# Order of the logit matmuls of two heads in the stick-breaking attention of a two-layer kernel

**Trace summary.** One profiled execution on the slowest core, in us unless ns is written; L12 is line 12 of the kernel. 1 busy time (PEld: TensorE's weight loads), 2 busy tenths in 40 slices (PEclk: granted clock), 3 DMA queues, 4 the chain that ended last, 5 costly groups with the idle time before them and its releaser, 6 DMA issues.

```text
span 2789.7 us, 33055 instructions
## 1 busy us (share of the span) xinstructions
PE 2676.7 (96%) x12560; PEld 2185.0 (78%) x12560; DVE 1536.8 (55%) x2296; ACT 796.0 (29%) x1359; POOL 226.3 (8%) x110
## 2 busy tenths in 40 slices
PE   8998989999999999989989999989899999999998
PEld 6776878888888887877777877767778888888886
DVE  6667464344443456553333476666657555656466
ACT  2244231111111114453333343442452211111122
POOL 6304200000000000012211121100000000000000
PEclk9997999999999999999999999989899999999999
DMA  3403113232222232321010000011102111111111
GB/s 117 33 8 121 31 53 91 75 92 85 79 79 87 88 111 27 54 90 34 25 33 25 23 16 23 16 31 60 46 26 66 53 45 45 52 38 53 37 53 68
DMA packets 198062, 152.93 MB, mean 55 GB/s; under 512 B 53944, under 2 KB 174272, under 8 KB 197952
## 3 DMA queue, kind: packets, MB, share of 16 engines
q1 hardware_dynamic: 179824, 120.74, 15.0%
q10 hardware_dynamic: 18128, 30.71, 4.3%
HBM read 143.04 MB, written 8.41 MB: 54 GB/s over the span
## 4 chain that ended last, share of the span: by engine, by line
PE 89%; DVE 6%; issue 2%; ACT 2%; DMA 1%; SPq 0%; DVEq 0%; ACTq 0%
PE pd L754 27%; PE pd L756 25%; PE pd L755 25%; PE pt L1329 1%; PE pt L1313 1%; PE pt L754 1%; PE pt L961 1%; PE pt L979 1%; PE pt L1331 1%; PE pt L774 1%; PE pt L756 1%; PE pt L755 1%; PE pt L982 1%; DVE tail L2390 1%; PE pd L1303 1%
## 5 line engine op out<-in xcount | busy, mean ns | idle before, releaser
L754 PE MATMUL pd<-actT_hi,st_hi 128*128 128x512 f32 x1872 | 758.7, 405 | 10.6 <-DVE st_lo L2226 8.2
L756 PE MATMUL pd<-actT_hi,st_lo 128*128 128x512 f32 x1872 | 740.4, 396 | 0.0
L755 PE MATMUL pd<-actT_lo,st_hi 128*128 128x512 f32 x1872 | 739.8, 395 | 0.0
L754 PEld LDWEIGHTS pd<-actT_hi,st_hi 128*128 128x128 f32 x1872 | 357.6, 191 | 92.3 <-issue 8.6
L756 PEld LDWEIGHTS pd<-actT_hi,st_lo 128*128 128x128 f32 x1872 | 357.6, 191 | 77.1
L755 PEld LDWEIGHTS pd<-actT_lo,st_hi 128*128 128x128 f32 x1872 | 358.3, 191 | 67.1
L754 PE MATMUL pd<-mv_hi,hid_hi 128*128 128x512 f32 x864 | 337.5, 391 | 3.2 <-DVE acc L2482 1.5
L755 PE MATMUL pd<-mv_lo,hid_hi 128*128 128x512 f32 x864 | 337.0, 390 | 0.0
L756 PE MATMUL pd<-mv_hi,hid_lo 128*128 128x512 f32 x864 | 336.9, 390 | 0.0
L1650 ACT ACTIVATE mv_hi<-raw 128x1024 fp32r<-128x1024 f32 x54 | 55.9, 1056 | 608.3 <-PE pd L756 477.9
L1499 ACT ACTIVATE evac<-pd 128x1024 f32<-128x1024 f32 x76 | 77.9, 1025 | 452.5 <-PE pd L756 452.5
(11 more groups left out here) (334 smaller groups left out, 3958.4 us busy)
## 6 DMA issues: line engine op xcount, KB each, us to landing
raw<-in_w_ff SPq DMA_DIRECT2D x64, 512.0 KB, 4.0
ada_raw<-in_w_ada ACTq DMA_DIRECT2D x64, 384.0 KB, 3.3
raw<-in_w_up SPq DMA_DIRECT2D x44, 512.0 KB, 3.8
raw<-in_w_in SPq DMA_DIRECT2D x30, 512.0 KB, 3.8
raw<-in_w_down SPq DMA_DIRECT2D x22, 512.0 KB, 3.5
acc<-in_x SPq DMA_DIRECT2D x16, 512.0 KB, 6.2
raw<-in_w_out SPq DMA_DIRECT2D x12, 512.0 KB, 3.5
raw<-in_w_ple_gate SPq DMA_DIRECT2D x8, 512.0 KB, 4.1
```

Of the source, the lines that this page charges most:

```text
L754: pe.matmul(out_ap, a_hi, b_hi, start=start, stop=False, skip_group_check=check)
L755: pe.matmul(out_ap, a_hi, b_lo, start=False, stop=False, skip_group_check=check)
L756: return pe.matmul(out_ap, a_lo, b_hi, start=False, stop=stop, skip_group_check=check)
```

**Starting point.**

| | us |
|---|---|
| median of the runs | 2801.21 |
| profiled execution, its own time | 2791.51 |
| its span | 2789.7 |
| TensorE matmuls busy | 2676.7 (96%) |
| VectorE busy | 1536.8 (55%) |
| ScalarE busy | 796.0 (29%) |
| GpSimd busy | 226.3 (8%) |
| TensorE's share of the chain that ended last | 89% |
| the stage of the change, 1593 to 1990 us | 397.0 |
| in it: TensorE, VectorE, ScalarE, GpSimd busy | 375.05, 273.94, 162.74, 37.53 |

**Task.**

```python
def stick_breaking_attention(q, k, v):
    ...
    for blk in range(s // SB_BLOCK):
        q_start = blk * SB_BLOCK
        k_end = q_start + SB_BLOCK
        logits = jnp.einsum("bqhd,bkhd->bhqk", q[:, q_start:k_end],
                            k[:, :k_end]).astype(jnp.float32) * scale
        strict = (q_start + jnp.arange(SB_BLOCK))[:, None] > jnp.arange(k_end)[None, :]
        log_beta = jax.nn.log_sigmoid(logits)
        log_keep = jnp.where(strict, jax.nn.log_sigmoid(-logits), 0.0)
        log_tail = lax.cumsum(log_keep, axis=3, reverse=True) - log_keep
        weights = jnp.where(strict, jnp.exp(log_beta + log_tail), 0.0).astype(v.dtype)
        outs.append(jnp.einsum("bhqk,bkhd->bqhd", weights, v[:, :k_end]))
```

**Change tried.** The steps of a pair are ordered by query block, chunk, head instead of query block, head, chunk. `scores3` now issues the logits of both heads of a query block and chunk in one call, head by head in turn for each of the three passes, into two banks. It is called at the end of every odd step instead of at the start of every step, and waits until both logits of the pair of steps before have been read. In odd steps the transposes of `turn3` stand ahead of the other work instead of behind it. Nothing is changed on the other engines but the order of the steps.

```diff
--- before.py
+++ after.py
@@ -405,7 +405,7 @@
             n_ += k
 
 
-        BSTEPS = [(hh, qt, c) for qt in range(8) for hh in range(2) for c in range(1 + (qt > 3))]
+        BSTEPS = [(hh, qt, c) for qt in range(8) for c in range(1 + (qt > 3)) for hh in range(2)]
         NB = len(BSTEPS)
         NS = 4 * NB
 
@@ -1288,21 +1288,27 @@
                               lambda: split_up_to(i, pp, 4), lambda: split_up_to(i, pp, 6),
                               before, lambda s: jobs2(i, pp + 1, PLAN_A[1][s]))
 
-            def scores3(z):
-                pair, hh, qt, c, nt, kt0 = stick_step(z)
+            def scores3(z0):
+
+                pair, _, qt, c, nt, kt0 = stick_step(z0)
                 (q_hi, q_lo), (k_hi, k_lo) = att2[pair % 2]["q"], att2[pair % 2]["k"]
-                if z >= 2:
-                    pe.wait_ge(b_stick, z - 1)
-                if z % NB == 0:
+                if z0:
+                    pe.wait_ge(b_stick, z0)
+                if z0 % NB == 0:
                     pe.wait_ge(jb_lo, 4 * NJ1 + NL2 * (4 + pair) + 4)
-                b, k0 = slice(64 * hh, 64 * hh + 64), kt0 * P
-                o = pd[:, 1, z % 2 * HB:z % 2 * HB + nt * P]
-                last = passes(o, q_hi[b, qt * P:(qt + 1) * P], q_lo[b, qt * P:(qt + 1) * P],
-                              k_hi[b, k0:k0 + nt * P], k_lo[b, k0:k0 + nt * P], True, c == 1, True)
+                k0 = kt0 * P
+                o = [pd[:, 1, hh * HB:hh * HB + nt * P] for hh in range(2)]
+                for n, (q, k) in enumerate(((q_hi, k_hi), (q_hi, k_lo), (q_lo, k_hi))):
+                    for hh in range(2):
+                        b = slice(64 * hh, 64 * hh + 64)
+                        last = pe.matmul(o[hh], q[b, qt * P:(qt + 1) * P], k[b, k0:k0 + nt * P], start=n == 0,
+                                         stop=n == 2 and c == 1, skip_group_check=True)
+                        if n == 2 and c == 1:
+                            last.then_inc(b_s, 1)
                 if c == 0:
-                    last = pe.matmul(o[:, (nt - 1) * P:nt * P], ident_r[:, :], drop_r[:, :], start=False, stop=True,
-                                     skip_group_check=True)
-                last.then_inc(b_s, 1)
+                    for hh in range(2):
+                        pe.matmul(o[hh][:, (nt - 1) * P:nt * P], ident_r[:, :], drop_r[:, :], start=False, stop=True,
+                                  skip_group_check=True).then_inc(b_s, 1)
 
             def turn3(z):
                 nt = stick_step(z)[4]
@@ -1385,16 +1391,18 @@
 
             scores3(0)
             for s in range(NS + 4):
-                if s + 1 < NS:
-                    scores3(s + 1)
                 if s >= 4:
                     outputs3(s - 4)
+                if s % 2 and 2 <= s < NS + 2:
+                    turn3(s - 2)
                 if s < 3 * NB:
                     jobs2(0, 5 + s // NB, PLAN_B[1][s % NB])
                 else:
                     beside3(s)
-                if 2 <= s < NS + 2:
+                if s % 2 == 0 and 2 <= s < NS + 2:
                     turn3(s - 2)
+                if s % 2 and s + 1 < NS:
+                    scores3(s + 1)
 
 
             def second_row(r):
```

**Estimate beforehand.** The prediction took TensorE to bound the stage: 22 us saved on full-width pairs and 6 on narrower ones, less 8 given back, a net of 20 us from 2801 to about 2780 us, range 2760 to 2801.

**After the run.** Run time went up by 0.77%.

Nine runs of the kernel after gave a median of 2822.84 us (2804.9 to 2826.6), nine of the kernel before 2799.36 us. The ratio is 1.0077, 95% interval 1.0061 to 1.0093: the change costs about 21.6 us (0.0077 x 2799).

The account below looks back on a forecast made before the run.

Parts of the forecast that it names:

- TensorE bounds the stage, so its time comes off the end: In the stage: matmuls cover 375 of TensorE's 397 us and nearly all listed waits are short, so time saved there counts.
- Two passes run side by side, a full-width pair takes 1.2 instead of 2.1 us: Full-width logits: passes of 64 partitions, issued in turn from the two halves, overlap; 24 such pairs save 22 us.
- Narrow pairs save 0.25 us, bound by weight loads: The 24 narrower pairs of logits: six weight loads bound a pair; about 0.25 us saved each, 6 us in all.
- The shorter slack gives 8 us back: Logits wait for the previous pair's second sigmoid, and the odd head's scan and product have about two steps: 8 us lost.
- 28 us are saved: TensorE's logits in the stage: 22 us from full-width pairs and 6 us from narrower ones, before anything is given back.
- The other side, 2839 us: No overlap, only 10 us saved, TensorE waits half a microsecond in each of 96 steps, 48 us; slower had chance 0.10.
- The net of 20 us: Whole kernel: 28 us saved in TensorE's logits less 8 us given back, from 2801 to about 2780 us.

**Why the prediction was wrong.**

The forecast was 2780 us (2760 to 2801) and faster; measured were 2823 us and slower by 0.77%.

The main cause: the change makes TensorE wait for output banks that ScalarE and VectorE empty too late. (An output bank is the bank in PSUM in which the product with v adds up one head's outputs for four query blocks; ScalarE's copy and VectorE's sum move it out, and only then may TensorE write it again.) With this copy and this sum moved ahead of the sigmoids and scans of their step, and nothing else, the changed kernel took 2769 us instead of 2823; TensorE's waits for the sum fell from 25.8 to 0.8 us, and the mean granted clock of the stage rose from 0.84 to 0.90. The change brings this wait about in two ways. The new order wants a bank back after two steps instead of three, the second head's in the middle of a pair and the first head's at a change of pair; the order alone, with logits issued as before, took 2818 us, and with the copies moved 2789. And the paired logits are issued at the end of a step, right ahead of the products that write the bank, while the copies stand in program order behind those logits' sigmoids; with the pair issued ahead of the filler work, the changed kernel took 2774 us.

Point by point:

- **TensorE bounds the stage, so its time comes off the end.** The first half held, the second did not. TensorE's busy time fell from 376 to 358 us, but its idle time rose from 22 to 59 us. TensorE stayed full only as long as the others kept up with it.
- **Two passes run side by side, a full-width pair takes 1.2 instead of 2.1 us.** Right: 1.19 against 2.10 us. The page "TensorE: Matmul & The Clock Gate" of the Trainium skill (Part 3, The mechanism) says that matmuls in different row groups of the array run at the same time, and that the engine pulls weight loads for a free row group ahead of running matmuls. This case agrees with the first, by the 1.19 us. Beyond the second, it shows whole passes starting ahead, and not weight loads alone: with all passes of one head put ahead of those of the other in the program, the other's first pass still started ahead of the first head's second, and the pair took 0.90 us from its first pass to the matmul behind it, against 0.89 in turn.
- **Narrow pairs save 0.25 us, bound by weight loads.** Too small: a pair of one key block took 0.48 us, where each head had taken 0.47 alone (1912.95 to 1913.42 in the kernel before), so it saved 0.46 us. Six loads in a row, at 0.11 us each, would have taken 0.66; they did not bound the pair.
- **The shorter slack gives 8 us back.** This is the step that failed. The forecast followed one chain, logits to sigmoid to product to transpose, and priced the wait of a pair of logits for the sigmoids of the pair before. That wait does not occur: among TensorE's waits in the stage none stands at the logits. In the chain ScalarE's wait for transposes fell (189.7 to 81.4 us) while its wait for logits rose (13.2 to 138.2 us), as these now came late. The forecast didn't ask which other buffers the new order and the new place of the logits touch. The output banks were in the diff's reach: a bank's next use is a number of steps away, and that number is set by the order of the steps. Instead of 8 us, TensorE's idle time rose by 37 us, and the clock took an estimated 35 more (next point).
- **A wait costs what it lasts.** This was taken for granted. In the stage the granted clock fell from 0.92 to 0.84; length times (1 - clock), an estimate of what the clock costs, rose from 32 us (398.0 x 0.08) to 67 us (417.0 x 0.16). In the new order alone the idle time grew by 6 us, and the clock took some 23 more: after a 1.08 us wait it stood at 0.55 for 15 us (near its lower level, 1.2 GHz instead of 2.4), with the passes 0.43 instead of 0.23 us apart.
- **28 us are saved.** Too small as well. The stage less its idle time and less what the clock costs went from 344 us (398.0 - 22.0 - 32) to 291 us (417.0 - 59.1 - 67), an estimated 53 us. That is less than the 72 given back, and so the stage grew by 19 us.
- **The other side, 2839 us.** It supposed no overlap and half a microsecond of wait in each step. The overlap came; the waits were fewer and longer (about 2.3 us each for the sum that frees a bank, 11 times), and in all the idle time rose by 37 us, with an estimated 35 more through the clock. So the slow side was right in its sign and wrong in its overlap.

The net of 20 us that was forecast does appear once the banks are emptied in time: 2769 us against 2790 us for the kernel before with the same move. That it is the same number is luck, as it is made of other terms. Between the profiled executions of these two kernels, whose stages differ by 26.7 us, the stage less idle time and cost of the clock fell by an estimated 44 us (392.2 - 12.4 - 39 against 365.5 - 31.6 - 37) where 28 were forecast, and idle time rose by 19 us where 8 were forecast.

What stays open: why some waits are followed by a low clock and others not. In the kernel with the new order alone a wait of 1.08 us comes at the same place of the first three pairs; behind the first the clock stayed at 1.00 (1641 to 1656 us), behind the second and third it fell (0.55 from 1731 to 1746 us, 0.50 from 1826.5 to 1840). In the kernel before, a wait of 0.96 us at this place of the second pair was followed by passes at full speed. And with the copies moved the kernel before idles only 12.4 us in the stage, at a clock of 0.90 and not 0.92. That waits for the banks lower the clock is thus borne out by the two kernels in which the clock rose when these waits went (0.84 to 0.90, and 0.87 to 0.92 with the order alone), but how is not shown. Nor is it shown why the pair issued ahead of the filler work helps nearly as much as the copies moved (2774 against 2769 us), as 19.3 of the 25.8 us of waits for the sum remain with it; idle time fell by 16 us there, and the clock rose to 0.89. The two moves together were not tried, nor what the remaining 15.7 us of waits for the low halves would give.

**What to carry to other kernels.**

When the order of steps changes, list every buffer that is kept per head or per block and count, before and after, the steps between its last use and its next; look in each engine's program for what stands ahead of the instruction that frees it. Put the copies that free a buffer ahead of the next step's work, since they depend on nothing new; here this was worth about 50 us in the changed kernel and 5 us in the kernel before. And when TensorE is the bound, a saving in its stream also takes slack from the engines that feed it, and a wait can cost more than it lasts: with the new order alone 6 us more of idle time went with an estimated 23 us more lost to the clock.

**What the runs showed of the hardware that was not expected.**

- Matmuls of 64 partitions each, from the two halves of the partitions, run side by side without being issued in turn: three passes of one head put ahead of three of the other in the program took 0.90 us, alternating ones 0.89.
- In the kernel with the new order alone, one wait of 1.08 us was followed by 15 us (1731 to 1746) at a granted clock of 0.55, with TensorE busy for 14.43 of these 15 us. The same 15 us of the trace of the kernel with the same order and the copies moved had a clock of 1.00. An equal wait one pair earlier was not followed by a low clock.
